# A transformer layer with expert retrieval: block 0's strips, block 1's dots and block 1's V rows each move one stage

**Trace summary.** The page is one execution under the profiler, slowest core; times in us unless marked ns, Lnnn a source line. Parts: engine busy times, 40 slices in busy tenths (PEclk is TensorE's granted clock), DMA queues, the critical chain, the costliest instruction groups (busy, mean ns, idle before and its releaser), DMA issues.

```text
span 3122.8 us, 25984 instructions
## 1 busy us (share of the span) xinstructions
PE 2614.4 (84%) x8445; PEld 1331.8 (43%) x8445; DVE 2143.2 (69%) x4681; ACT 479.4 (15%) x950; POOL 1577.1 (51%) x1320
## 2 busy tenths in 40 slices
PE   6999927779677777768878999999998988988886
PEld 3446513336343322224444555555544444444443
DVE  6033585668856465556667988888977878778774
ACT  1021113331243100014440000000000000000000
POOL 0000361115405366646656777777766666667660
PEclk9999968889888888889989999999999999999998
DMA  5135674548726689979999999999999999999992
GB/s 215 53 108 174 204 243 169 174 139 347 261 87 235 240 321 328 343 248 393 373 376 381 401 401 401 400 386 404 392 402 405 368 405 402 401 405 401 403 401 101
DMA packets 306678, 959.52 MB, mean 307 GB/s; under 512 B 28656, under 2 KB 83696, under 8 KB 305008
## 3 DMA queue, kind: packets, MB, share of 16 engines
q0 software_dynamic: 185472, 675.37, 57.1%
q1 hardware_dynamic: 114912, 246.44, 21.7%
q10 hardware_dynamic: 6160, 36.05, 2.9%
HBM read 920.00 MB, written 37.75 MB: 307 GB/s over the span
## 4 chain that ended last, share of the span: by engine, by line
DMA 20%; POOL 12%; PE 12%; DVE 7%; issue 4%; ACT 0%; DVEq 0%; SPq 0%; ACTq 0%
POOL arena L875 12%; DMA arena<-in_peer_v,arena 10%; DMA arena<-in_peer_u,arena 7%; PE bank L1381 5%; PE bank L1389 4%; DMA arena<-in_u_tiles 3%; DVE arena L663 2%; DVE arena L591 1%; PE bank L1310 1%; PE bank L1367 1%; DVE arena L405 0%; DVE arena L736 0%; DVE arena L532 0%; DVE arena L572 0%; DVE arena L524 0%
## 5 line engine op out<-in xcount | busy, mean ns | idle before, releaser
L875 POOL DMA_INDIRECT arena<-in_peer_u,arena x640 | 833.9, 1303 | 863.2 <-DVE arena L576 367.8
L875 POOL DMA_INDIRECT arena<-in_peer_v,arena x640 | 727.5, 1137 | 455.0 <-issue 153.4
L591 DVE SCALAR_TENSOR_TENSOR arena<-arena 128x1024 f32<-128x1024 f32 x640 | 764.2, 1222 | 228.4 <-DMA arena<-in_peer_u,arena 225.5
L1381 PE MATMUL bank<-arena 128*128 128x384 f32 x2048 | 711.6, 503 | 93.8 <-DMA arena<-in_u_tiles 87.3
L1389 PE MATMUL bank<-arena 128*128 128x512 f32 x1536 | 683.0, 594 | 6.2 <-DVE arena L736 6.2
L663 DVE SCALAR_TENSOR_TENSOR arena<-arena 128x1024 f32<-128x1024 f32 x384 | 493.0, 1284 | 138.6 <-DMA arena<-in_peer_v,arena 115.1
L1381 PEld LDWEIGHTS bank<-arena 128*128 128x128 f32 x2048 | 402.0, 197 | 411.8 <-DMA arena<-in_u_tiles 99.8
L1389 PEld LDWEIGHTS bank<-arena 128*128 128x128 f32 x1536 | 292.7, 191 | 349.6 <-issue 317.0
L1310 PE MATMUL bank<-arena 128*32 128x512 f32 x1024 | 251.8, 710 | 139.9 <-DMA arena<-in_peer_v,arena 139.9
L1108 ACT ACTIVATE arena<-bank 128x384 f32<-128x384 f32 x128 | 62.4, 491 | 1247.3 <-PE bank L1381 1223.1
L1287 PE MATMUL bank<-arena 128*128 128x384 f32 (+1 forms) x768 | 235.5, 461 | 2.5 <-issue 2.4
(11 more groups left out here) (142 smaller groups left out, 1890.6 us busy)
## 6 DMA issues: line engine op xcount, KB each, us to landing
arena<-in_u_tiles SPq DMA_DIRECT2D x128, 512.0 KB, 15.4
arena<-in_peer_v SPq DMA_DIRECT2D x128, 512.0 KB, 17.4
arena<-in_w_out SPq DMA_DIRECT2D x64, 512.0 KB, 4.4
arena<-in_wq_chunks SPq DMA_DIRECT2D x48, 512.0 KB, 4.4
gates_scratch<-arena ACTq DMA_DIRECT2D x12, 2048.0 KB, 10.2
arena<-gates_scratch SPq DMA_DIRECT2D x32, 768.0 KB, 21.0
arena<-in_w_in_chunks SPq DMA_DIRECT2D x24, 512.0 KB, 3.3
arena<-in_peer_u,arena POOLq DMA_INDIRECT x640, 10.9
```

Of the source, the lines that this page charges most:

```text
L591: dve.scalar_tensor_tensor(row, row, 1.0, x1_row(b), ALU.mult, ALU.mult, accum_out=into).then_inc(u_free, 1)
L875: pool.indirect_dma_start(g_rows[:, slot, :], None, table, bass.IndirectOffsetOnAxis(ap=indices, axis=0)).then_inc(g_loaded[slot], 16)
L1381: mm = pe.matmul(bank[:, j % 2, 0:DT], ut_ring[:, j % UT_RING, c, :], uqk[:, c, DENSE_FIRST * P:(DENSE_FIRST + DENSE) * P], start=(c == 0) ...
```

**Starting point.**

| | before |
|---|---|
| median of 3 runs | 3112.87 us (3105.26 to 3120.46) |
| profiled execution | 3124.6 us, span 3122.8 us |
| TensorE matmul busy | 2614.4 us (84%) |
| VectorE busy | 2143.2 us (69%) |
| ScalarE busy | 479.4 us (15%) |
| GpSimd busy | 1577.1 us (51%) |
| moved by DMA | 959.52 MB, mean 307 GB/s |

**Task.**

```python
h = layer_norm(x)
# mixer: causal pooling (512 columns) and stick-breaking attention (8 heads x 64)
mix = concat(pool_mixer(u), stick_breaking_attention(q, k, v)) @ w_out
h = layer_norm(alpha * h + mix)
# PEER: 128 x 128 experts, 8 heads, top 16 per head
q = (h @ w_query).reshape(T, 8, 2, 128)
scores = einsum('thpc,pnc->thpn', q, sub_keys)      # top 16 of each half, 256 sums, top 16
hid = einsum('td,thkd->thk', h, u_table[idx])       # a row of U for each pick
act = gelu(hid) * softmax(best_s)
ffn = einsum('thk,thkd->td', act, v_table[idx])     # a row of V for each pick
out = layer_norm(alpha * h + ffn)
```

**Change tried.** Block 0's strips (the gathers of V and the TensorE products) run inside attention 6 and 7 instead of beside attention 7 and the last queries. The picks of blocks 2 to 4 are made ahead of block 1's dots, and no longer among them; the dots run during the last queries and among the hot batches. Block 1's strips are gone: its V rows are gathered and added by VectorE in the dense stage, ahead of the late dots. In part 0 and part 2 the picks run three heads ahead of their dots, instead of one. The fill rates are changed to suit.

```diff
--- before.py
+++ after.py
@@ -51,7 +51,7 @@
 DVE_GATED = 4
 HOT_BANK = (0, 2)
 
-LANE_BLOCKS = PARTS[0]
+LANE_BLOCKS = PARTS[0][:1]
 W_RING = 3
 GATHER_RING = 10
 EARLY_RING = 4
@@ -68,6 +68,7 @@
 CANDS = sum(ROW_LEN)
 HIST = TOPK
 PIECES = 7
+HEADS_AHEAD = 3
 
 
 def need(engine, semaphore, value):
@@ -349,6 +350,7 @@
 
             return [e for e, w in enumerate(W_ORDER) if w == (kind, k)][time] + 1
 
+        ADD_BLOCKS = (1,) + PARTS[2]
         LN2_ORDER = (0, 1, 5, 6, 7, 2, 3, 4)
 
 
@@ -361,11 +363,7 @@
         def lanes_of(b):
             return [("lane", b, 32 * j + t) for t in range(P // LANES) for j in range(LANES)]
 
-        def side_by_side(a, b):
-            return [row for _, row in sorted([((i + 0.5) / len(a), row) for i, row in enumerate(a)] + [((i + 0.5) / len(b), row) for i, row in enumerate(b)],
-                                             key=lambda e: e[0])]
-
-        ROWS = (u_of(0) + u_of(1, 0, 40) + side_by_side(u_of(1, 40), lanes_of(0)) + lanes_of(1)
+        ROWS = (u_of(0) + lanes_of(0) + u_of(1) + [("v", 1, k) for k in range(PICKS)]
                 + [("u", b, h * TOPK + k) for h in range(PEER_HEADS) for b in PARTS[2] for k in range(TOPK)]
                 + [("v", b, k) for b in PARTS[2] for k in range(PICKS)])
         row_number = {row: g for g, row in enumerate(ROWS)}
@@ -505,6 +503,7 @@
                 softplus(b, 0, 1)
                 between(1.0)
                 if b not in (0, 2):
+                    between(2.5)
                     norm_1(b - 1)
                 then()
                 for i in range(1, b + 1):
@@ -604,15 +603,21 @@
                         made += 1
 
             def early_work():
-                yield from pick_head(0, 0)
+                for h in range(HEADS_AHEAD):
+                    yield from pick_head(0, h)
                 dve.wait_ge(x1_back[0], 32)
-                for h in range(1, PEER_HEADS):
-                    yield from picks_beside(pick_head(0, h), dots(0, h - 1, hid_early[0]), TOPK)
-                yield from dots(0, PEER_HEADS - 1, hid_early[0])
+                for h in range(HEADS_AHEAD, PEER_HEADS):
+                    yield from picks_beside(pick_head(0, h), dots(0, h - HEADS_AHEAD, hid_early[0]), TOPK)
+                for h in range(PEER_HEADS - HEADS_AHEAD, PEER_HEADS):
+                    yield from dots(0, h, hid_early[0])
 
             def middle_work():
                 for h in range(PEER_HEADS):
-                    yield from picks_beside(pick_head(1, h), dots(1, h, hid_early[1]), TOPK)
+                    yield from pick_head(1, h)
+
+            def dots_of_block_1():
+                for h in range(PEER_HEADS):
+                    yield from dots(1, h, hid_early[1])
 
             def act_early(b):
                 dve.wait_ge(hid_early_gelu, b + 1)
@@ -637,18 +642,21 @@
             norm_1(1)
             pool_mix(1)
             early = Filler(early_work())
-            early.fill(122.0)
+            early.fill(105.0)
             for b in (2, 3, 4, 5):
-                attention(b, lambda share: early.fill(3.6 * share))
+                attention(b, lambda share: early.fill(4.4 * share))
             early.finish()
             middle = Filler(middle_work())
-            middle.fill(70.0)
-            attention(6, lambda share: middle.fill(2.6 * share), lambda: (early.finish(), gates_of_part(0), act_early(0)))
-            attention(7, lambda share: middle.fill(3.0 * share), lambda: keep_indices(0, V_BANK))
+            middle.fill(60.0)
+            gates_of_part(0)
+            act_early(0)
+            attention(6, lambda share: middle.fill(4.4 * share), lambda: keep_indices(0, V_BANK))
+            attention(7, lambda share: middle.fill(4.4 * share))
             norm_1(BLOCKS - 1)
             middle.finish()
+            block_1 = Filler(dots_of_block_1())
+            block_1.fill(100.0)
             gates_of_part(1)
-            act_early(1)
 
 
             slot_now = [0]
@@ -658,16 +666,22 @@
                 rows = wait_row(dve, row)
                 need(dve, v_free, rank[row])
                 if k == 0:
-                    dve.wait_ge(res_init, PARTS[2].index(b) + 1)
-                n = PARTS[2].index(b) * PICKS + k
-                dve.scalar_tensor_tensor(res[b], rows, hid_late[:, n:n + 1], res[b], ALU.mult, ALU.add).then_inc(v_free, 1)
+                    dve.wait_ge(res_init, ADD_BLOCKS.index(b) + 1)
+                weight = hid_early[1][:, k:k + 1] if b == 1 else hid_late[:, PARTS[2].index(b) * PICKS + k:PARTS[2].index(b) * PICKS + k + 1]
+                dve.scalar_tensor_tensor(res[b], rows, weight, res[b], ALU.mult, ALU.add).then_inc(v_free, 1)
+
+            def rows_of_block_1():
+                dve.wait_ge(act_early_ready, 2)
+                for k in range(PICKS):
+                    add_row(1, k)
+                    yield 1.37
 
             def norm_2(b):
                 dve.wait_ge(ln_loaded[2], 32)
                 if b in LANE_BLOCKS:
                     dve.wait_ge(res_made, b + 1)
                 else:
-                    dve.wait_ge(v_free, (PARTS[2].index(b) + 1) * PICKS)
+                    dve.wait_ge(v_free, (ADD_BLOCKS.index(b) + 1) * PICKS)
                 n = norm_stats(res[b])
                 ended_in["var", b] = slot_now[0]
                 yield 1.6
@@ -679,12 +693,16 @@
                     yield from dots(b, h, hid_late[:, cols(r, PICKS)])
 
             def late_work():
-                yield from pick_head(2, 0)
+                rows = rows_of_block_1()
+                for h in range(HEADS_AHEAD):
+                    yield from picks_beside(pick_head(2, h), rows, PICKS // HEADS_AHEAD)
+                yield from rows
                 dve.wait_ge(x1_back[2], 48)
-                for h in range(1, PEER_HEADS):
-                    yield from picks_beside(pick_head(2, h), late_dots(h - 1), len(PARTS[2]) * TOPK)
+                for h in range(HEADS_AHEAD, PEER_HEADS):
+                    yield from picks_beside(pick_head(2, h), late_dots(h - HEADS_AHEAD), len(PARTS[2]) * TOPK)
                 ended_in["picks"] = slot_now[0]
-                yield from late_dots(PEER_HEADS - 1)
+                for h in range(PEER_HEADS - HEADS_AHEAD, PEER_HEADS):
+                    yield from late_dots(h)
                 ended_in["dots"] = slot_now[0]
                 gates_of_part(2)
                 dve.wait_ge(late_gelu, 1)
@@ -709,7 +727,6 @@
             for r in range(2):
                 steps.link(dve.tensor_copy(pick_cols[:, r, :], pick_cols[:, r, :].bitcast(U32)))
             dve.tensor_copy(pick_cols[:, 2, :], gate_all[:, dense_picks]).then_inc(picks_split, 1)
-            keep_indices(1, SCORE_BANK)
             add_lanes(0)
             late = Filler(late_work())
             dve.wait_ge(picks_kept, 3)
@@ -725,8 +742,9 @@
                     n = t * BATCH + k
                     m = dve.tensor_scalar(key1_hot[:, slot, k], iota_k[:], pick_rows[:, 0, n:n + 1], pick_rows[:, 2, n:n + 1], ALU.is_equal, ALU.mult)
                 m.then_inc(key1_made, 1)
-                late.fill(0.5)
-            add_lanes(1)
+                block_1.fill(1.4)
+            block_1.finish()
+            act_early(1)
 
             for j in range(TILES):
                 slot_now[0] = j
@@ -739,7 +757,7 @@
                 late.fill(9.8)
             slot_now[0] = TILES
             late.finish()
-            dve.wait_ge(v_free, len(PARTS[2]) * PICKS)
+            dve.wait_ge(v_free, len(ADD_BLOCKS) * PICKS)
 
 
             tail = LN2_ORDER[4:]
@@ -1066,15 +1084,15 @@
                 act.wait_ge(act_early_turned, b + 1)
                 act.activation(act_t[b], bank[:, from_bank, 0:P], ACT.Copy).then_inc(act_early_kept, 1)
 
-            attention(6, then=lambda: (gate_exps(0), gelu_early(0)))
-            attention(7, then=lambda: keep_acts(0, Q_BANK[0]))
+            gate_exps(0)
+            gelu_early(0)
+            attention(6, then=lambda: keep_acts(0, Q_BANK[0]))
+            attention(7)
             load_h0(BLOCKS - 1)
             rsqrt_seed()
             x1_out(BLOCKS - 1)
             query_copies(2)
             gate_exps(1)
-            gelu_early(1)
-            keep_acts(1, Q_BANK[0])
             for r in range(3):
                 act.wait_ge(picks_turned, r + 1)
                 act.activation(pick_rows[:, r, :], bank[:, r, 0:DT], ACT.Copy).then_inc(picks_kept, 1)
@@ -1101,6 +1119,10 @@
                     if t % STAGE_BATCHES == STAGE_BATCHES - 1:
                         act.wait_ge(gates_copied, t + 1)
                         act.dma_start(g_dram[k].rearrange("p n t -> p (n t)"), stage[k % 2].rearrange("p n t -> p (n t)")).then_inc(gates_stored[k % 2], 16)
+
+            gelu_early(1)
+            act.wait_ge(lanes_done, P // LANES)
+            act.activation(res[1].rearrange("p (c n) -> p c n", c=DCH), x1_row(1), ACT.Copy, scale=ALPHA).then_inc(res_init, 1)
 
             for j in range(TILES):
                 act.wait_ge(hid_done, j + 1)
```

(15 more changed lines are left out.)

**Outcome.** Change in run time: -3.8%.

| | before | after |
|---|---|---|
| median | 3112.03 us (4 runs) | 2995.6 us (4 runs, 2992.93 to 2997.77) |
| ratio to before | | 0.9624, 95% interval 0.9599 to 0.965 |
| span of the profiled execution | 3122.8 us | 2991.8 us |
| VectorE busy | 2143.2 us (69%) | 2306.4 us (77%) |
| moved by DMA | 959.52 MB, 307 GB/s | 959.46 MB, 321 GB/s |

The kernel is 3.8% faster, 117 us by the ratio and 131 us by the two profiles. The bytes are the same; the gaps between them are shorter.

What follows compares the result with a forecast made beforehand. DMA was taken to set the dense stage's time at 403 GB/s, with unchanged bytes filling idle gaps ahead of it. 3113 - 232 (earlier dense start) + 167 (block 1's V rows) + 12 = 3060 us, range 2995 to 3110 us.

Steps and rivals of the forecast that it cites:

- attention 6 and 7: Two attention blocks that take in block 0's 128 strip rows; forecast to get some 30 us longer.
- the last queries: Queries beside dots alone, after the strips leave: 96 us of products, about 120 us with weights and 76 rows on DMA.
- the hot batches: Stage of hot matrices without block 1's V rows: about 3.7 us a batch, so 178 us.
- the start of the dense stage: Where the dense tiles begin: forecast at 1410 us instead of 1642, 232 us earlier.
- the end of the dense stage: About 115 rows after the last tile, at the DMA rate; final norms behind them cost a few us; sum adds 12.
- The ten-slot ring: Slower case, dense-stage tail: about 115 rows at 1.8 us instead of 1.3, tail 60 us longer; chance of slower 0.09.
- The strips were to hold up the two attention blocks: Same slower case: each attention step waits for ten rows, start only 140 us earlier; 3200 us with the tail, chance 0.09.
- 67 MB of DMA: Block 1's 128 V rows added to the dense stage: 167 us more at 403 GB/s.

**Why the prediction had the direction and the mechanism right and the size wrong.**

The forecast was 3060 us, 53 us faster than before, with a range of 2995 to 3110 us; measured were 2995.6 us, 117 us faster. The time lies at the very edge of the range, and the gain is over twice the forecast one. The direction followed from the mechanism; that the time still lies inside the range, by 0.6 us, is luck: the sum missed by 64 us.

**The main cause.** Block 0's strips left the last queries for attention 6 and 7, where the DMA engines were half idle (share 0.56). Of their 128 rows of V, 102 (53 MB) were gathered during the last queries before, and 26 in the two attention blocks already. The two attention blocks moved 191 GB/s before and 304 after, and grew by 33 us; the last queries fell from 327 to 117 us. With all of these strips put back beside the last queries and nothing else undone, the changed kernel took 3167.5 us: 168 us more, and more than the kernel before. The strips' own 86 us on TensorE are too few for that: the queries grew by 207 us. Bytes are not the whole price either. Before, the last queries moved 99 MB at 303 GB/s; at the 391 GB/s that they reach without strips these would take 253 us, so about 74 of their 327 us came with the lower rate. What lowers the rate when strips and dots share the ring was not tested.

**Forecast and borne out: attention 6 and 7.** They were to grow by some 30 us and grew by 33. The last queries were put at about 120 us and took 117.

**Forecast too short: the hot batches.** They were to take 178 us at 3.7 us each, and took 190 (196 with the 6 us ahead of them), VectorE busy for 192 of the 196. This made the gain 18 us smaller than forecast, not larger.

**The step that failed first: the start of the dense stage.** The forecast put it at 1410 us, 232 us earlier than before. It was at 1363, 279 us earlier. Two terms made the forecast too late. First, it began at attention 6 (801 us before) as if nothing ahead of it moved, but attention 6 began at 761. The change also picks three heads of part 0 ahead of the first dots, and fills 105 us instead of 122 ahead of attention 2. VectorE's wait for the reload of x1, ahead of those dots, fell from 44.0 to 12.5 us, attention 2 began 47 us earlier and attention 6 began 40 us earlier. With one head ahead as before, and all else as changed, the wait was 45.2 us and the kernel lost 33 us (0.9729 against 0.9624 of the time before). Second, the stages that the forecast names end at 1385 us (attention 6 starts at 801, both blocks take 256 + 30, the queries 120, the hot batches 178), and not at 1410: 25 us of its sum belong to no stage, and the trace after has only 6 us between the queries and the hot batches, which are counted with them here. So 40 + 25 us too late, 18 us too early in the hot batches, and 0 in attention 6, 7 and the queries together, which is the 47 us.

**The second step that failed: the end of the dense stage.** It was to grow by 167 us of DMA, plus 12 us since the final norms would come behind the row additions left over after the last tile. It grew by 148. The bytes were right: by the windows' rates 66.8 MB more, 168 us at 397 GB/s. The end had the wrong sign. Before, 62.8 us lay between the last gathered row and the kernel's end, with TensorE still at its last tiles and 35 GB/s on DMA. Now the remainder of 155 us stands last (112 row additions, about 115 were forecast), TensorE has ended at 2810 us, and 26.8 us follow: 36 us saved. The remainder was to move at the DMA rate. It runs at 363 instead of 398 GB/s, which costs 155 x (1 - 363/398) = 14 us, and VectorE waits for no row in it: it is the additions that pace it. 168 - 36 + 14 = 146 us, and 148 were measured.

**The rivals that the forecast weighed.** The ten-slot ring was to slow the remainder to 1.8 us a row. It ran at 155 / 112 = 1.38 us a row, VectorE 143.4 of 155 us busy, so the ring was no limit. The strips were to hold up the two attention blocks until the dense stage began only 140 us earlier. The blocks grew by 33 us, and the stage began 279 us earlier.

**What the rows cost in the dense stage, and what not.** "67 MB of DMA" is the right amount only in the balance. With half of block 1's rows gathered and each added twice, the time stayed at 2993.0 us: the early tiles kept their 10.3 us each, TensorE busy throughout, at 249 GB/s. With all rows gathered and half of the additions cut short, it stayed at 2989.6 us: DMA moved 403 GB/s in the tiles and TensorE waited, busy for 40.4 to 44.0 of 50 us. In the changed kernel TensorE (50.0 of 50 us), VectorE (47.6) and DMA (403 GB/s) are all nearly full in those tiles, and taking load off DMA or off VectorE alone gave nothing; load off TensorE was not tried. With 11.2 us of late work beside each tile instead of 9.8, nothing remained behind the last tile, and the time was still 3005.7 us. So the remainder is no loss that a larger fill takes away.

**What did not make the gain.** With only block 1's V rows moved in the old kernel (and with them the picks of blocks 5 to 7 three heads ahead), it took 3145.1 us, 26 us slower than before: 117 us less in the hot batches, 146 us more in the dense stage. The move may pay in the change because it leaves DMA time in the hot batches for block 1's dots, of which fewer now stand in attention 6 and 7 (11 gathers of U instead of 36). That is argued and not shown: the dots were not moved alone, and how much each partner is worth was not measured.

The Trainium skill, Perfetto Trace Analysis, section Optimization Strategy, says that a kernel may have several regimes with a different most-contended engine in each, and that interleaving them may then improve it. The runs here agree in the one case (the strips in attention, which moved 191 GB/s before, instead of beside the queries: 168 us) and not in the other (rows from a stage at 374 GB/s into one at 397: 26 us lost).

**What to carry to other kernels.**

- Write the DMA rate beside each stage, and move traffic from stages that run at the full rate into those far below it. Between two nearly full stages (374 and 397 GB/s here) a move alone gained nothing, although it emptied the first.
- Add up a forecast stage by stage from the trace, so that no us stand in the sum without a stage: 25 did here. When a change touches several stages, walk the trace from the start and look for the first instruction that moves. A single 44 us wait ahead of the stages under discussion was worth 33 us here.
- Ask what stands last. Work that is left over behind the main loop may hide another engine's tail instead of adding to it (36 us here). If several engines are nearly full in the loop, taking load off one of them may give nothing, as it did here for DMA and for VectorE.

**What the runs showed of the hardware.**

- Indirect gathers (4 KB a row and partition) and loads together moved 401 to 403 GB/s in 50 us windows of the dense stage, before and after the change, and no slice of a page here (about 75 us each) shows over 406. A full DMA share was not always this rate: the last queries moved 391 GB/s at a share of 1.01, and the hot batches before 386 at 1.00. The Trainium skill, DMA: Bandwidth & Descriptors, section Bandwidth, gives 425 GB/s for a 16 MB load with the other core of the pair idle, and about 358 GB/s with both streaming. One core ran here, and the 403 GB/s lie between the two.
- TensorE's granted clock was lower where it waited: 1.00, the upper level of 2.4 GHz, in the tiles where it was busy for 50.0 of 50 us; 0.93 to 0.94 on the mean in the same tiles with half of the additions cut short, where it was busy for 40.4 to 44.0 us; and 0.51, almost wholly the lower level of 1.2 GHz, over the 155 us of the remainder in which it did nothing.
- Row additions that follow one another directly into the same sum came every 1.39 us (20 of them took 27.67 us from the first start to the last end), against a mean of 1.284 us busy each.
